# Seven query weight chunks loaded from the end of the heads on, into memory that later holds gathered rows

## The diff under test

Query chunks 4 to 10 no longer pass the raw ring. From the end of the heads stage on (all pairs' values are done) they are loaded between the ring's loads into seven places in the big tile that are free then: two each in row slots 0 and 1, and three in the attention's work space, which row slots 6 and 7 cover later. They are split from there. The other 59 chunks keep the ring of four, now numbered without those seven, so a ring load waits for the split of the fourth chunk before it in the ring. The first gathers into slots 0, 1, 6 and 7 wait for the splits of query chunks 5, 7, 9 and 10.

```diff
+EARLY_WQ = {4: 0, 5: 1, 6: 2, 7: 3, 8: 4, 9: 5, 10: 6}
+N_EARLY = len(EARLY_WQ)
+EARLY_LOADS = (4, 6, 8, 10, 12, 13, 14)
+IN_RING = [m for m in range(SPLITS) if m - M_WQ not in EARLY_WQ]
...
+B_EARLY = [0, CH, 2 * CH, 3 * CH, B_AT, B_AT + CH, B_AT + 2 * CH]
+EARLY_IN_SLOT = {0: 5, 1: 7, 6: 9, 7: 10}
...
-        def raw_landed(eng, L, n, i=0):
-
-            n = nth(L, SPLITS, n, i, 4)
-            eng.wait_ge(landed[n % RAW], (n // RAW + 1) * 16)
+        def ring_number(L, m):
+
+            return (L + m // SPLITS) * len(IN_RING) + IN_RING.index(m % SPLITS)
+
+        def chunk_raw(L, m):
+
+            if m - M_WQ in EARLY_WQ:
+                return col(B_EARLY[EARLY_WQ[m - M_WQ]], CH)
+            return raw[:, ring_number(L, m) % RAW, :]
+
+        def raw_landed(eng, L, m):
+
+            if m - M_WQ in EARLY_WQ:
+                eng.wait_ge(early_in[EARLY_WQ[m - M_WQ]], (L + 1) * 16)
+            else:
+                n = ring_number(L, m)
+                eng.wait_ge(landed[n % RAW], (n // RAW + 1) * 16)
...
-            nc.scalar.activation(split(L, m, 0, 0, CH), raw[:, nth(L, SPLITS, m) % RAW, :],
+            nc.scalar.activation(split(L, m, 0, 0, CH), chunk_raw(L, m),
                                  ACT.Copy).then_inc(hi_done, 1)
...
-            nc.vector.tensor_tensor(split(L, m, 1, 0, CH), raw[:, nth(L, SPLITS, m) % RAW, :],
+            nc.vector.tensor_tensor(split(L, m, 1, 0, CH), chunk_raw(L, m),
                                     split(L, m, 0, 0, CH).bitcast(F32),
                                     ALU.subtract).then_inc(split_done, 1)
...
+            def load_next(L, m):
+
+                n = ring_number(L, m) - RAW
+                last = n // len(IN_RING) * SPLITS + IN_RING[n % len(IN_RING)]
+                sp.wait_ge(split_done, last + 1)
+                load(L, m)
+
+            def load_early(L, j):
+
+                m = M_WQ + list(EARLY_WQ)[j]
+                if j == 0:
+
+                    sp.wait_ge(av_done, (L + 1) * PAIRS)
+                sp.dma_start(chunk_raw(L, m), stream[L * SPLITS + m, :, :]).then_inc(early_in[j], 16)
...
             for L in range(depth):
-                for n in range(RAW, SPLITS):
+                for n in IN_RING[RAW:]:
                     load_next(L, n)
+                    if n - M_BR in EARLY_LOADS:
+                        load_early(L, EARLY_LOADS.index(n - M_BR))
...
                     if before >= 0:
                         pool.wait_ge(slot_done, L * SLOTS + USES[r][before] + 1)
+                    elif r in EARLY_IN_SLOT:
+
+                        pool.wait_ge(split_done, L * SPLITS + M_WQ + EARLY_IN_SLOT[r] + 1)
```

More of the change, by code:

```diff
@@ L169 @@
 assert B_MG + 14 * CH <= B_CACT and B_ADA0 + 2 * CH <= B_Y and B_CACT + D <= B_ADA and 2 * CH == ROW
+B_EARLY = [0, CH, 2 * CH, 3 * CH, B_AT, B_AT + CH, B_AT + 2 * CH]
+assert 4 * CH <= B_GT and 6 * ROW <= B_AT < 7 * ROW and B_AT + 3 * CH <= 8 * ROW
+EARLY_IN_SLOT = {0: 5, 1: 7, 6: 9, 7: 10}
 B_YT0 = B_QP
@@ L240, in build @@
         landed = [sem(f"landed{s}") for s in range(RAW)]
+        early_in = [sem(f"early_in{j}") for j in range(N_EARLY)]
         params_in = sem("params_in")
@@ L405, in token_half @@
             return tensor.rearrange("p (k t) -> p k t", t=T)[:, k0:k1, t * P:(t + 1) * P]
-        def raw_landed(eng, L, n, i=0):
-            n = nth(L, SPLITS, n, i, 4)
-            eng.wait_ge(landed[n % RAW], (n // RAW + 1) * 16)
+        def ring_number(L, m):
[10 more added lines that the diff above has]
+                eng.wait_ge(landed[n % RAW], (n // RAW + 1) * 16)
         def act_high(act, L, m, i=0):
-            raw_landed(act, L, m, i)
+            m, i = nth(0, 0, m, i, 4), 0
+            raw_landed(act, L, m)
             act.wait_ge(chunk_done, nth(L, SPLITS, m + 1, i, 4))
-            nc.scalar.activation(split(L, m, 0, 0, CH), raw[:, nth(L, SPLITS, m) % RAW, :],
+            nc.scalar.activation(split(L, m, 0, 0, CH), chunk_raw(L, m),
                                  ACT.Copy).then_inc(hi_done, 1)
         def dve_low(dve, L, m, i=0):
-            dve.wait_ge(hi_done, nth(L, SPLITS, m + 1, i, 4))
-            nc.vector.tensor_tensor(split(L, m, 1, 0, CH), raw[:, nth(L, SPLITS, m) % RAW, :],
+            m, i = nth(0, 0, m, i, 4), 0
+            dve.wait_ge(hi_done, nth(L, SPLITS, m + 1))
+            nc.vector.tensor_tensor(split(L, m, 1, 0, CH), chunk_raw(L, m),
                                     split(L, m, 0, 0, CH).bitcast(F32),
@@ L456, in _, with load @@
             sp.dma_start(cact, cB).then_inc(c_in, 16)
[L458 to L466, removed]
+            def load(L, m):
+                n = ring_number(L, m)
+                sp.dma_start(raw[:, n % RAW, :], stream[L * SPLITS + m, :, :]).then_inc(landed[n % RAW], 16)
+            def load_next(L, m):
[8 more added lines that the diff above has]
+                sp.dma_start(chunk_raw(L, m), stream[L * SPLITS + m, :, :]).then_inc(early_in[j], 16)
             def load_first(k):
@@ L478, in _ @@
             load_first(3)
-            load(0, 0, 0, 0)
+            load(0, 0)
             load_first(4)
             load_first(5)
-            load(1, 0, 0, 0)
+            load(0, 1)
             load_first(6)
             load_first(7)
-            load(2, 0, 0, 0)
-            load(3, 0, 0, 0)
+            load(0, 2)
+            load(0, 3)
             sp.dma_start(fg[:, :], final_g).then_inc(gain_in, 16)
```

## The computation

```python
def peer_ffn(h, w_q, sub_keys, u, v):
    q = (h @ w_q).reshape(B, S, PEER_HEADS, 2, PEER_HALF)      # w_q: 1024 x 2048
    sk = jnp.einsum('bshpd,hpnd->bshpn', q, sub_keys).astype(jnp.float32)
    top_s, top_i = lax.top_k(sk, PEER_TOPK)
    ...
    act = jax.nn.gelu(jnp.einsum('tkd,td->tk', jnp.take(u, ic, axis=0), hc), approximate=False)
    return jnp.einsum('tk,tkd->td', gc * act, jnp.take(v, ic, axis=0))

# one layer
proj = h @ w_in[l]
...
merged = (jax.nn.sigmoid(g_a) * (y_a @ w_branch_swa[l])
          + jax.nn.sigmoid(g_b) * (y_b @ w_branch_sb[l]))
x = x + gate1 * (merged @ w_out[l])
h2 = rms_norm(x, norm2_g[l]) * (1.0 + scale2) + shift2
x = x + gate2 * peer_ffn(h2, peer_wq[l], peer_subkeys[l], peer_u[l], peer_v[l])
```

## Baseline

| | |
|---|---|
| time, median of 3 runs | 1813.41 us (1812.28 to 1814.71) |
| profiled execution | 1813.2 us, span 1811.4 us |
| busy: PE, DVE, ACT, POOL | 82%, 74%, 32%, 28% of the span |
| granted TensorE clock, mean | 0.943 |
| DMA, mean over the span | 366 GB/s, 663.25 MB |
| gather queue (software_dynamic, ada too) | 578.85 MB, 77.9% of 16 engines' span |
| weight queue (hardware_dynamic) | 83.26 MB, 13.0% |
| weight loads (raw<-stream) | 132, 512.0 KB each |

### Its profile

The page is one execution under the profiler, slowest core; times in us unless marked ns, Lnnn a source line. Parts: engine busy times, 40 slices in busy tenths (PEclk is TensorE's granted clock), DMA queues, the critical chain, the costliest instruction groups (busy, mean ns, idle before and its releaser), DMA issues.

```text
span 1811.4 us, 17958 instructions
## 1 busy us (share of the span) xinstructions
PE 1488.4 (82%) x6040; PEld 887.9 (49%) x6040; DVE 1345.9 (74%) x3176; ACT 578.2 (32%) x1282; POOL 507.5 (28%) x556
## 2 busy tenths in 40 slices
PE   2999989877877778778789998998777777778887
PEld 2888987332333333333378988853333333333333
DVE  7887988867677777765578886987777767777555
ACT  3465553222222222322245655432221222221222
POOL 0000023433333333343200000343333433433330
PEclk8999999999898999898999999999989998998999
DMA  9777869999999999999957763899999999999995
GB/s 379 260 250 247 283 244 419 422 421 421 422 421 422 421 421 421 421 421 421 422 215 253 250 204 125 344 418 422 422 421 421 422 422 421 421 421 422 422 421 221
DMA packets 102620, 663.25 MB, mean 366 GB/s; under 512 B 11776, under 2 KB 11904, under 8 KB 31488
## 3 DMA queue, kind: packets, MB, share of 16 engines
q0 software_dynamic: 79488, 578.85, 77.9%
q1 hardware_dynamic: 23040, 83.26, 13.0%
HBM read 661.01 MB, written 1.05 MB: 365 GB/s over the span
## 4 chain that ended last, share of the span: by engine, by line
DMA 43%; PE 37%; DVE 14%; ACT 4%; issue 2%; SPq 0%; DVEq 0%; ACTq 0%
DMA late<-pairs,big 22%; DMA big<-pairs,big 20%; PE yac L700 17%; PE acc L445 10%; PE pg L445 4%; DVE big L1056 2%; DVE late L1203 1%; DVE big L1203 1%; DVE wsp L424 1%; PE acc L567 1%; PE acc L594 1%; ACT big L874 1%; PE yac L690 1%; DMA big<-ada 1%; ACT wsp L417 1%
## 5 line engine op out<-in xcount | busy, mean ns | idle before, releaser
L700 PE MATMUL yac<-big 128*128 128x512 f32 x1216 | 607.2, 648 | 182.4 <-ACT big L874 180.7
L700 PEld LDWEIGHTS yac<-big 128*128 128x128 f32 x1216 | 242.6, 206 | 528.3 <-issue 280.4
L700 PE MATMUL yac<-late,big 128*128 128x512 f32 x832 | 402.9, 626 | 65.8 <-ACT big L874 65.7
L1411 POOL DMA_INDIRECT big<-pairs,big x304 | 290.0, 954 | 588.6 <-PE yac L700 470.2
L700 PEld LDWEIGHTS yac<-late,big 128*128 128x128 f32 x832 | 164.8, 202 | 291.2 <-issue 197.8
L1411 POOL DMA_INDIRECT late<-pairs,big x208 | 195.9, 942 | 292.7 <-PE yac L700 263.6
L445 PE MATMUL acc<-hs,wsp 128*128 128x256 f32 x2016 | 258.9, 286 | 7.2 <-ACT big L809 7.2
L1203 DVE CUSTOM_DVE_ANT_0 big<-big,acc 128x1024 f32<-128x1024 f32 x148 | 179.8, 1220 | 106.6 <-DMA big<-pairs,big 106.0
L865 ACT ACTIVATE big<-big 128x4 f32<-128x4 f32 (+1 forms) x138 | 28.3, 205 | 708.2 <-DVE big L1203 708.2
L445 PEld LDWEIGHTS acc<-hs,wsp 128*128 128x128 f32 x2016 | 245.9, 191 | 15.1 <-ACT big L809 10.8
L1203 DVE CUSTOM_DVE_ANT_0 big<-big,pg 128x1024 f32<-128x1024 f32 x156 | 187.4, 1219 | 79.1 <-DMA big<-pairs,big 78.6
(11 more groups left out here) (139 smaller groups left out, 1109.4 us busy)
## 6 DMA issues: line engine op xcount, KB each, us to landing
raw<-stream SPq DMA_DIRECT2D x132, 512.0 KB
big<-ada_pairs POOLq DMA_DIRECT2D x40, 1024.0 KB, 7.3
big<-ada SPq DMA_DIRECT2D x16, 512.0 KB, 13.8
big<-pairs,big POOLq DMA_INDIRECT x304, 21.5
late<-pairs,big POOLq DMA_INDIRECT x208
big<-subkeys SPq DMA_DIRECT2D x2, 1024.0 KB, 13.7
x<-xT SPq DMA_DIRECT2D x1, 1024.0 KB, 10.2
con<-consts SPq DMA_DIRECT2D x1, 706.0 KB, 4.4
```

The source lines that it names most:

```text
L700: mm = pe.matmul(yac[:, 2 * t + w, :], diag(n), row(L, n)[:, D + w * 512:D + (w + 1) * 512], start=(n % (SLOTS // TT) == 0), stop=(n % (SL ...
L1411: g.indirect_dma_start(row(L, n), None, pairs, bass.IndirectOffsetOnAxis(ap=col(Q_IDX + n).bitcast(U32), axis=0)).then_inc(row_in[SLOT_OF[ ...
```

## Timing with the edit

The kernel needs nearly the same time, 0.25% less.

| | before | after |
|---|---|---|
| time, median of 10 runs each | 1813.35 us (1811.27 to 1814.71) | 1808.62 us (1807.32 to 1811.8) |
| profiled execution, its span | 1813.2 us, 1811.4 us | 1810.18 us, 1808.4 us |
| busy PE, DVE (us) | 1488.4, 1345.9 | 1487.1, 1345.3 |
| DMA, mean over the span | 366 GB/s, 663.25 MB | 367 GB/s, 663.25 MB |

The ratio after to before is 0.9975, with a 95% interval of 0.9966 to 0.9983: 4.5 us faster (3.1 to 6.2). The profiled execution of after is one of its slower ones, so the two traces differ by 3.0 us only. Work and bytes are the same; what moved is when the bytes are asked for.

A forecast was written before the change was run, and what follows sets the result against it. The prediction took the query stage to set how early the full DMA engines can begin on the rows, with gather 8 limiting the gain: 2.0 us in layer 0 plus 0.4 in layer 1, 2.4 us off, 1811.2 us, range 1806.5 to 1816.0.

The forecast's parts named there:

- the forecast mechanism: Query stage: early loading takes chunks 10 to 14 (6.2 us) out of the DMA traffic between first gather and gather 8.
- earlier weights shorten nothing on TensorE: Query stage: no weight wait lies on TensorE's chain from 240.7 to 305.4 us, so earlier chunks gain nothing there.
- Gather 8 takes part of it back: Layer 0, query stage: gather 8 can't flow before 282.3, so only 2.0 us are gained, some 4 us idle DMA.
- Layer 0 gains more than layer 1: Gather 8 gains 2.0 us in layer 0, but 0.4 us in layer 1, where it was hardly late.
- layer 0's term: Layer 0, query stage: gather 8 flows from 282.3 at the earliest instead of 284.3, 2.0 us gained.
- the prediction's sum: Layer 0 before: 12.1 MB ahead of gather 8 take 28.6 us at 421 GB/s, so it gets the engines at 284.3.
- The sum of 2.4 us: Total gain forecast over the gathers of both layers: 2.0 us in layer 0 and 0.4 us in layer 1.
- The new gather waits: Gathers 6 and 7 wait for splits of chunks 9 and 10, ended by 269 us: no cost.
- The collision: Layer 0's branch stage: early loads, ada columns and ring chunks collide, losing about 6 us, giving 1817 us; slower had 0.13.

## Looking back

### Why the prediction was right in its mechanism, and what it mis-sized

**The main cause is the time at which the chunks are loaded.** With everything of the change kept and only the loads put back to their old times, the kernel took 1812.55 us, 0.9998 (0.9989 to 1.0007) of the kernel before. With the early loads it is 0.9975 (0.9966 to 0.9983): 4.5 us. In the kernel before, the DMA engines are full at about 421 GB/s from the first few us after the first gather to the end of a layer. Five weight chunks of 0.52 MB that now land before the first gather no longer stand between the experts' rows that GpSimd gathers. This was the forecast mechanism. The five are query chunks 10 to 14: chunk 10 is among the seven loaded early, and chunks 11 to 14 pass the ring sooner because those seven left it (the last is issued at 237.51 us in layer 0, 15 us ahead of the first gather).

**A removed weight wait is not the gain.** The prediction said that earlier weights shorten nothing on TensorE. The time from first gather to gather 8, which TensorE's order sets, is 26.73 us after and was 26.72 and 27.03 us before. With the loads put back to their old times it is also 26.74 and 26.73 us, so the 0.3 us in layer 1 aren't due to the early loads. The trace before has one wait for a raw chunk in each layer's query stage, on ScalarE, of 0.3 and 0.4 us.

**Gather 8 takes part of it back.** The prediction: gather 8 reuses the memory of the first gather and waits until TensorE has used up the rows there (a pick), at a fixed place in TensorE's order, so of 6.2 us in each layer all but 2.0 and 0.4 us becomes idle DMA ahead of it. The trace after has such a hole in each layer, with TensorE busy throughout, but it is smaller than forecast: 2.0 us in layer 0 and 3.4 us in layer 1, where 4.2 and 5.8 were forecast. When three further chunk loads (3.7 us of bytes) were put into layer 1, the hole shrank to 0.7 us, the time was 1809.33 us, 0.7 us more than without them and inside the noise, and the gather stage (first gather to VectorE's last additions to x) stayed at 661.8 us against 661.6.

**Layer 0 gains more than layer 1.** The prediction: 2.0 and 0.4 us, as layer 0 also loads the first chunk of the next layer there, and layer 1 was hardly behind. By the bytes of the first 100 us the rows come 2.5 and 0.6 us earlier. By the mean lengths of the gather stages, in the traces of seven kernels with and without early loads, it is 3.5 and 0.5 us; the traces of before and after alone give 2.0 and 0.8. Early loads in layer 0 alone gave 0.9982 (0.9973 to 0.9991) of the time before, in layer 1 alone 0.9992 (0.9983 to 1.0001). These intervals overlap, so it is the stages and not the times that tell the layers apart.

**The step that was off is the size of layer 0's term.** The prediction put it at 2.0 us, and most readings are above that. One reason is known: the prediction's sum took 421 GB/s from 1.9 us after the first issue on, which would be 3.4 MB in the first 10 us of the kernel before. Only 3.15 MB were moved, 0.6 us less, so its rows were further behind, and there was more to gain. The place of the loss was off too. The prediction had all of it as idle engines ahead of gather 8. Of the 3.7 us that went unused in layer 0 (1.56 MB), 2.0 us lie in that hole and 1.2 us in the first 10 us after the first gather, where the gathers have no chunks beside them and move 264 GB/s instead of 315; the rest comes later. The sum of 2.4 us is below the measured interval of 3.1 to 6.2 us. The time lies inside the range of 1806.5 to 1816.0 us, but that range is wide: a gain of over 0.2%, which is what came, had a chance of 0.29, and a change within 0.2% had 0.58.

**The new gather waits cost nothing that shows, and layer 0's branch stage took the loads in.** With the loads put back to their old times, gathers 6 and 7 waited as in the changed kernel, and the first 30 us after the first gather moved the same bytes as before (315 and 419 GB/s, against 315 and 418). The collision that the prediction named as the way to slower didn't come: in the branch stage of layer 0 the DMA share rose from 0.80 to 0.90, and the query stage began at 231.09 us, against 231.33.

**What stays open** is about 1 us. The first product step of layer 0's query stage took 6.63 us before and 5.88 after, and with it the first gather came 1 us earlier. Over 231 to 237 us the mean granted clock was 0.50 before (the 1.2 GHz level) and 0.72 after (part of it at 2.4 GHz), after TensorE had been busy for 2.8 and 2.5 of the 6 us ahead. The change need not be the reason: in the kernel before with extra loads in layer 1 only, whose layer 0 is unchanged, the step took 5.60 us at 0.74. Nor is it settled for layer 1's dense stages, which were 220.3 to 220.9 us long with early loads there and 219.1 to 220.4 us without, 0.9 us between the means. A loss of that size would outweigh what layer 1's gather stage gains.

The Trainium skill, "DMA: Bandwidth & Descriptors", section "Issuing engines are not separate DMA queues", says that transfers issued by SyncE and by GpSimd run on the same 16 engines and interleave. This case agrees: SyncE's chunks put back among GpSimd's gathers took the 4.5 us away again.

### What to carry to other kernels

Where one stage keeps the DMA engines full, bytes moved to a stage that leaves them room are gained only as far as the queue stays fed: look for the first transfer that waits for compute, and count what is queued ahead of it. Beyond that point freed DMA time turns into a hole, and a few extra bytes there cost little: 1.57 MB put there changed the time by 0.7 us, inside the noise. Small loads that compute needs soon are worth moving for a second reason: in a full queue they can come late long before the total of bytes says so. With three extra chunk loads in the kernel before, the needed chunks came 7.5 us apart.

### What the runs showed of the hardware that was not expected

Chunk loads beside a queue full of gathers got about a third of the engines. In the kernel before with three extra chunk loads, the waiting chunks came 7.5 us apart (they were split from 1157.81, 1165.33 and 1172.84 us on), each with one extra chunk beside it: 1.05 MB in 7.5 us is 140 GB/s, while the engines moved 412 to 422 GB/s. The profile counts the packets of that run by queue: from 1150 to 1170 us the weight queue moved 756 packets with 2.77 MB, the gather queue 760 packets with 5.56 MB. A chunk's rows are 4 KB and a gather's are 8 KB, so equal numbers of packets gave the chunks a third of the bytes. That the engines deal out turns by number and not by bytes is the reading that fits; other row sizes were not tried.

The Trainium skill, "DMA: Bandwidth & Descriptors", section "Queues, rings and completion order", says that each engine takes the queues that have work in turn, packet by packet. The counts above agree with that.
